# Queries of head pairs 2 to 4 projected and rotated as fillers of the attention stage

## What was changed

The first stage projects and rotates heads 0 and 1 only. It also stores the normalised query latents (`qn_spill`, 256 KB for each chunk), and its scheduler's step goes from 57 to 54. Queries of heads 2 to 7 (24 chunks, 48 heads' worth) become fillers of the attention stage: the latent and the rotary table are loaded for each chunk, TensorE projects a head in eight matmuls of 128x32, and VectorE multiplies the result straight into the query buffer. The fillers of a chunk start at least twelve slots after those of the one before, and at least two slots into the chunk two ahead of their own. There are three query buffers where there were four; the output buffer of head pair 1 shares its place with that of pair 4; the share of TensorE time that the filler rule aims at is raised by the added work. A key that may start is taken from anywhere in the list, where before only the first was.

```diff
-    STEP = 57.0
+    STEP = 54.0
...
         else:
             base = [("kv", a), ("ks", a), ("kvss", a), ("ql", j, 0), ("ql", j, 1), ("vs", a), ("qss", j), ("kv", o), ("kr", j), ("ks", o), ("kvss", o), ("qs", j, 0)]
-            for h in range(8):
-                base += [("qh", j, h)] + ([("vs", o)] if h == 1 else []) + ([("qs", j, h // 2)] if h in (3, 5, 7) else [])
+            base += [("qh", j, 0), ("vs", o), ("qh", j, 1)] + [("qs", j, u) for u in (1, 2, 3)]
...
         if final:
-            for h in range(8):
+            for h in range(2):
...
                 if b[2] == 1:
-                    add("V", ("qn", j), at(f) + 5, [("A", ("qss", j)), ("P", ("qh", j - 1, 7)) if j else None])
+                    add("V", ("qn", j), at(f) + 5, [("A", ("qss", j)), ("P", ("qh", j - 2, 1)) if j >= 2 else None, ("S", ("qn", j - 2)) if j >= 2 else None])
+                    add("S", ("qn", j), at(f) + 7, [("V", ("qn", j))])
...
+                    add("S", ("q", j), at(f) + 2, [("V", b)] + dead)
...
-    q_dram = nc.dram_tensor("q_spill", [NSL, 128, 8, 512], BF16, kind="Internal").ap()
+    q_dram = nc.dram_tensor("q_spill", [NSL, 128, 2, 512], BF16, kind="Internal").ap()
+    qn_dram = nc.dram_tensor("qn_spill", [NSL, 128, 2, 512], BF16, kind="Internal").ap()
...
-        WQ = ca.get("wq", [128, 2, 1024], BF16)
+        WQ = ca.get("wq", [128, 2, 256], BF16)
...
         RS2 = ca.get("rs2", [128, 512], F32)
+        ca.p += 1024
...
         pa = Arena(A0, B0)
-        QR = [pa.get("qr%d" % i, [128, 2, 512], BF16) for i in range(4)]
+        QR = [pa.get("qr%d" % i, [128, 2, 512], BF16) for i in range(3)]
+        QL = [pa.get("ql0", [128, 2, 512], BF16)]
...
         pb = Arena(B0, SBUF_END)
-        YT = pb.get("yt", [128, 4, TO], BF16)
+        YT = pb.get("yt", [128, 3, TO], BF16)
+        WQ2 = pb.get("wq2", [128, 2, 768], BF16)
+        TABL = pb.get("tabl", [128, 512], F32)
+        QL += [pb.get("ql1", [128, 2, 512], BF16)]
...
                 keys.append((("v", p, t), first, due + 3))
+        q_first, q_both = 0, set()
+        for m in range(NSL, 4 * NSL):
+            begin = [sidx[chunks[m - n] + (0, 0)] for n in (2, 0)]
+            q_first = max(begin[0] + 2, q_first + 14)
+            for h in range(2):
+                assert q_first < begin[1] - 9
+                keys.append((("q", m, h), q_first, min(begin[1] - 9, q_first + 8) + h))
         keys.sort(key=lambda en: (en[2], en[0][2], en[0][0]))
...
-        for part, (lo, hi, more) in enumerate(((0, cut, 5 * n_os + len(keys) - 16), (cut, NS - 20, 3 * (len(split) - n_os) + 16))):
+        for part, (lo, hi, more) in enumerate(((0, cut, 5 * n_os + len(keys) - 16 + 8 * NSL), (cut, NS - 20, 3 * (len(split) - n_os) + 16 + 24))):
...
@@ -683,21 +702,32 @@
         for k in range(NS):
...
-            urgent = any(due <= k + 2 * n + 3 for n, (en, first, due) in enumerate(keys))
+            urgent = any(due <= k + 2 * n + 3 for n, (en, first, due) in enumerate(keys[:24]))
...
+            def may_start(key):
+
+                en, at, _ = key
+                return at <= k and (en[0] != "q" or (en[1] in q_at if en[2] else en[1] - 1 in q_both and k >= q_at[en[1] - 1] + 12 or en[1] == NSL))
+
             while n_here < 3 and (debt >= 0.5 * UNIT or urgent or at_split // n_os and k >= NS - 10):
                 spare = [b for b in ready if b != open_bank and (ready[b] <= now or urgent)]
-                if keys and keys[0][1] <= k and spare and (reader <= now + 1500.0 or urgent):
-                    en, _, due = keys.pop(0)
-                    assert k <= due, (en, k, due)
+                able = [n for n, key in enumerate(keys) if may_start(key)][:1]
+                if able and spare and (reader <= now + 1500.0 or urgent):
+                    en, _, due = keys.pop(able[0])
+                    assert k <= due or en[0] == "q" and k <= sidx[chunks[en[1]] + (0, 0)] - 6, (en, k, due)
                     b = min(spare, key=lambda b: ready[b])
                     fb[en] = (b, taken[b])
                     taken[b] += 1
                     reader = max(reader, now + 1300.0) + (1400.0 if en[0] == "kn" else 700.0)
+                    if en[0] == "q":
+                        debt -= UNIT
+                        q_at[en[1]] = k
+                        if en[2]:
+                            q_both.add(en[1])
                     ready[b] = reader - LEAD
                     fill[k].append(en)
                     urgent = False
@@ -752,6 +782,11 @@
             for i in range(max(0, n - 3), n):
                 q.wait_ge(s_qd[i % 3], 16 * (i // 3 + 1))
 
...
+                elif k == "qn":
+                    j = en[1]
+                    for i in range(2):
+                        q.wait_ge(free_sem("ql", j, i), freed("ql", j, i))
+                    e.dma_start(out=qn_dram[j], in_=QN[j % 2][:]).then_inc(s_qnd[j % 2], 16)
...
+            for m in range(NSL, 4 * NSL):
+                events.append((q_at[m - 1] + 0.7 if m > NSL else 28, 0, "n", m))
...
+                elif kind == "n":
+                    jn = chunks[n][1]
+                    if n == NSL:
+                        wait_qn_stored(q, NSL)
+                    else:
+                        wait_read(q, ("q", n - 1, 1))
+                    transfer_before(last)
+                    b, r = 2 * jn // 4, 32 * (2 * jn % 4)
+                    e.dma_start(out=TABL[64:96, :], in_=tab_dram[b, 0, r:r + 32, :]).then_inc(s_tabl, 16)
+                    e.dma_start(out=TABL[96:128, :], in_=tab_dram[b, 1, r:r + 32, :]).then_inc(s_tabl, 16)
+                    if n >= NSL + 2:
+                        wait_filled(q, ("q", n - 2, 1))
+                    e.dma_start(out=QL[n % 2][:], in_=qn_dram[jn]).then_inc(s_qnl[n % 2], 16)
+                    last.append((s_qnl[n % 2], 16 * ((n - NSL) // 2 + 1)))
...
+                        m = e.matmul(bank_of(*en), lhsT=WQ[:, i, h * 128:(h + 1) * 128], rhs=QN[j % 2][:, i, :], start=(i == 0), stop=(i == 1))
...
+                elif en[0] == "q":
+                    n, h = en[1], 2 * (chunks[en[1]][0] - 1) + en[2]
+                    q.wait_ge(s_wq2, 16)
+                    q.wait_ge(s_qnl[n % 2], 16 * ((n - NSL) // 2 + 1))
+                    for i in range(2):
+                        for c in range(4):
+                            w0 = 128 * h + 32 * c
+                            m = e.matmul(b[32 * c:32 * c + 32, :], lhsT=WQ2[:, i, w0:w0 + 32], rhs=QL[n % 2][:, i, :], start=(i == 0), stop=(i == 1))
...
-                q.wait_ge(s_ql[m_ % 4], 16 * (m_ // 4 + 1))
+                if m_ < NSL:
+                    q.wait_ge(s_ql[m_ % 3], 16 * (m_ // 3 + 1))
+                else:
+                    for h in range(2):
+                        wait_read(q, ("q", m_, h))
...
+                if k == 2:
+                    wait_qn_stored(q, NSL)
...
+                elif en[0] == "q":
+                    m = en[1]
+                    pm, jm = chunks[m - 3]
+                    q.wait_ge(s_qk, sidx[(pm, jm, 1, last_slot(jm))] + 1)
+                    q.wait_ge(s_tab1, 1)
+                    q.wait_ge(s_tabl, 32 * (m - NSL + 1))
+                    q.wait_ge(s_ff[bk], n + 1)
+                    e.tensor_tensor(out=QR[m % 3][:, en[2], :], in0=b, in1=TABL[:], op=ALU.mult).then_inc(s_fr[bk], 1)
...
+            e.memset(TABL[0:64, :], 1.0).then_inc(s_tab1, 1)
...
+                if m == 3:
+                    e.dma_start(out=WQ2[:], in_=wq_in.rearrange("p (k c) -> p k c", k=2)[:, :, 256:1024]).then_inc(s_wq2, 16)
```

More of the change, by code:

```diff
@@ L214, in schedule @@
                     dead = [("P", en) for en in (("ks", o), ("kr", j), ("vs", o), ("ss", o), ("ql", j, 1))] if final and h == 1 else []
-                    add("S", ("q", m), at(f) + 2, [("V", b)] + dead)
+                    add("S", ("q", j), at(f) + 2, [("V", b)] + dead)
                 if h == 0 and j:
-                    add("S", ("tabo", j), at(f) - 10, [late if j >= 2 else None, ("V", ("qh", j - 1, 7))])
+                    add("S", ("tabo", j), at(f) - 10, [late if j >= 2 else None, ("V", ("qh", j - 1, 1))])
         gates = [gate_no(c) for c in (range(8 * j, 8 * j + 8))]
@@ L262, in schedule @@
             for k in range(4):
-                add("P", ("b", k), at(0.97) + k, [D("wkv"), ("V", ("vs", o)), ("P", ("qh", j, 7)), ("P", ("b", k - 1)) if k else None])
+                add("P", ("b", k), at(0.97) + k, [D("wkv"), ("V", ("vs", o)), ("P", ("qh", j, 1)), ("P", ("b", k - 1)) if k else None])
                 add("V", ("b", k), at(0.98) + k, [("P", ("b", k))])
@@ L528, in build @@
         s_qd = [sem("q%d_stored" % i) for i in range(3)]
+        s_qnd = [sem("q_latent%d_stored" % i) for i in range(2)]
+        s_wq2 = sem("wq_rest_loaded")
+        s_tab1 = sem("later_table_ones_set")
+        s_tabl = sem("later_table_loaded")
+        s_qnl = [sem("q_latent%d_loaded" % i) for i in range(2)]
         s_gact = sem("gate_act_step")
@@ L538, in build @@
         s_vp1 = sem("vp_ones_made")
```

(64 more changed lines are left out.)

26 lines of the change are left out of this document (15 added, 11 removed), and 2 rows, old and new, of the table WORK.

## The computation

```python
def mla_group(q_lat, kv_lat, k_rope, positions, q_a_norm, w_q_b, kv_a_norm, w_kv_b):
    q = (rmsnorm(q_lat, q_a_norm) @ w_q_b).reshape(B, S, 8, 64 + 32)
    q_nope, q_pe = q[..., :64], rope(q[..., 64:], positions)
    kv = (rmsnorm(kv_lat, kv_a_norm) @ w_kv_b).reshape(B, S, 8, 64 + 64)
    ...   # causal softmax(q_nope k_nope + q_pe k_pe) v, S = 8192

h = rmsnorm(x, norm_gain)
q_lat, kv_lat, k_rope, q_s, k_s, v_s, gate = split(h @ w_in)   # q_lat has 256 columns
y = concatenate([mla_group(...), swa_group(...)]) * silu(gate)  # 8 full heads, 8 window-128 heads
x = rmsnorm(x + y @ w_out, final_norm)
```

## Where the time went without the edit

| | |
|---|---|
| time, median of 3 runs | 1605.28 us (1602.73 to 1611.31) |
| profiled execution, span of the slowest core | 1603.7 us |
| spans of the eight cores | 1591.8 to 1603.7 us |
| busy over the span: PE, ACT, DVE, POOL | 92%, 86%, 55%, 20% |
| mean granted TensorE clock of that core | 0.979 |

### Profiler output for the unedited kernel

The page is one execution under the profiler, slowest core; times in us unless marked ns, Lnnn a source line. Parts: engine busy times, 40 slices in busy tenths (PEclk is TensorE's granted clock), DMA queues, the critical chain, the costliest instruction groups (busy, mean ns, idle before and its releaser), DMA issues.

```text
span 1603.7 us, 56014 instructions; the slowest of 8 cores (1591.8 to 1603.7 us)
## 1 busy us (share of the span) xinstructions
PE 1468.5 (92%) x22931; PEld 738.9 (46%) x22978; DVE 884.8 (55%) x1184; ACT 1385.9 (86%) x1946; POOL 316.4 (20%) x295
## 2 busy tenths in 40 slices
PE   3889999999996899999999999999999999998993
PEld 1334444444432454455555444455544454454541
DVE  6868878877967552213554122464222356566657
ACT  3588888787774899999999999999999988898992
POOL 1224454445565110000110000011000010000000
PEclk9999999999997999999999999999999999999997
DMA  7963345335215311221122222211222031334444
GB/s 184 209 202 100 111 142 155 94 91 157 71 47 124 99 42 48 92 70 62 50 55 65 74 78 62 64 43 42 78 87 78 29 88 32 130 126 155 138 155 158
DMA packets 43961, 155.95 MB, mean 97 GB/s; under 512 B 5568, under 2 KB 7232, under 8 KB 41408
## 3 DMA queue, kind: packets, MB, share of 16 engines
q1 hardware_dynamic: 41696, 144.90, 28.7%
q0 software_dynamic: 2016, 7.47, 3.1%
HBM read 106.86 MB, written 52.95 MB: 100 GB/s over the span
## 4 chain that ended last, share of the span: by engine, by line
PE 74%; DVE 9%; issue 7%; ACT 6%; DMA 2%; POOL 1%; DVEq 0%; SPq 0%; POOLq 0%; ACTq 0%
PE psx L1128 26%; PE psx L974 13%; PE psx L1154 12%; PE psx L1170 6%; PE psx L1107 5%; ACT pt L1302 5%; PE psx L1024 2%; PE psx L1035 2%; DVE rc L1563 1%; PE psx L987 1%; PE psx L1045 1%; PE psx L1004 1%; PE psx L1091 1%; PE psx L1085 1%; DVE ob L1525 1%
## 5 line engine op out<-in xcount | busy, mean ns | idle before, releaser
L1302 ACT ACTIVATE pt<-psx 128x512 bf16<-128x512 f32 (+2 forms) x1306 | 1001.7, 898 | 54.2 <-PE psx L1128 50.3
L1128 PE MATMUL psx<-qr,kt 128*32 128x512 bf16 (+3 forms) x9216 | 744.4, 365 | 17.8 <-ACT pt L1302 9.9
L1128 PEld LDWEIGHTS psx<-qr,kt 128*32 128x32 bf16 x9216 | 300.7, 95 | 345.4 <-issue 239.2
L1154 PE MATMUL psx<-pt,vp 128*32 128x512 bf16 (+3 forms) x4608 | 340.0, 362 | 5.1 <-issue 3.5
L1509 DVE TENSOR_TENSOR rr<-psx,xo 128x512 f32<-128x512 f32 x128 | 88.0, 690 | 371.8 <-PE psx L1107 370.7
L1170 PE MATMUL psx<-pt,vp 128*32 128x512 bf16 (+3 forms) x2304 | 226.8, 363 | 2.1 <-issue 2.1
L1668 POOL TENSOR_TENSOR ps<-px,eb 128x512 bf16<-128x512 f32 x128 | 169.6, 1344 | 178.2 <-ACT px L1271 153.2
L1693 POOL COPY swp<-rc 64x512 f32<-64x512 f32 x31 | 19.5, 628 | 910.2 <-DVE rc L1548 910.2
L1107 PE MATMUL psx<-wo,g 128*32 128x512 bf16 x1792 | 156.2, 383 | 14.3 <-DVE g L1536 6.7
L1154 PEld LDWEIGHTS psx<-pt,vp 128*32 128x32 bf16 x4608 | 137.3, 96 | 65.0 <-issue 9.5
L974 PE MATMUL psx<-ho,w3g 128*128 128x512 bf16 x499 | 119.4, 383 | 5.6 <-DVE qst L1435 3.9
(11 more groups left out here) (140 smaller groups left out, 1599.1 us busy)
## 6 DMA issues: line engine op xcount, KB each, us to landing
xt<-xt SPq DMA_DIRECT2D x15, 2048.0 KB, 10.6
xo<-x_own SPq DMA_DIRECT2D x32, 512.0 KB, 4.3
r_spill<-rr SPq DMA_DIRECT2D x32, 512.0 KB, 3.1
xo<-r_spill SPq DMA_DIRECT2D x32, 512.0 KB, 4.3
out<-ob SPq DMA_DIRECT2D x32, 512.0 KB, 2.9
q_spill<-qst SPq DMA_DIRECT2D x32, 256.0 KB, 4.2
g_spill<-sg SPq DMA_DIRECT2D x16, 512.0 KB, 3.9
qr<-q_spill SPq DMA_DIRECT2D x32, 256.0 KB, 3.5
```

Of the source, the lines that this page charges most:

```text
L1128: m = e.matmul(PSX[rows, o:o + 512 - c0], lhsT=KT[hh][:, k0:k0 + 32], rhs=QR[m_ % 4][:, hh, c0:512], start=True, stop=not (diag and t == 0))
L1154: m = e.matmul(bank(VB)[32 * c:32 * c + 32, c0:512], lhsT=VP[:, kbs[t], 2 * hh, 32 * half:32 * half + 32], rhs=PT[(2 * d + hh) % 5][:, t, ...
L1302: m = e.activation(out=PT[k % 5][:, part, 0:w], in_=src, func=AF.Exp)
```

## Expected

The prediction took TensorE to bound the first stage and mostly ScalarE to pace attention. 24 us gained less 11.5 us lost gives 12.5 us, so 1605.3 - 12.5 = 1592.8 us, predicted as 1593 us, range 1577 to 1614.

## Timing with the edit

Run time went up by 1.6%.

The kernel became slower. The changed kernel took 1632.0 us (median) beside 1604.6 us for the kernel before on the same chip; the ratio is 1.0156, with a 95% interval of 1.0126 to 1.0185. The profiled execution spans 1632.1 us. Executions in which part of the chip was disturbed are left out of every time and ratio from here on (with them the changed kernel's median is 1632.8 us).

What follows compares the result with a forecast made beforehand.

Steps and rivals of the forecast that it cites:

- The gain of the first stage: First stage, TensorE-paced: 21 us of projection and 6 us of waits, less about 3 us for last chunk's window attention: 24 us gained.
- The 6 us of TensorE's waits for VectorE: First stage: of 8.2 us that TensorE waits for VectorE over 56 heads, three quarters, 6 us, should go.
- The price of 0.44 us per head: End of first stage: eight matmuls, taken as four heads, in 3.53 us, so 0.44 us of TensorE per head back to back.
- The cost of the same work in attention: Attention: half of the 21 us of returning TensorE work lost, 10.5 us, plus 1 us for late query buffers: 11.5 us.
- The 1 us for late query buffers: Attention: first scores that wait for a late query buffer, 1 us more lost.
- The rival that attention is full: Attention: TensorE already full throughout, so all 21 us come back; within the slower case, slower by over 0.5% given 0.18.
- its strongest slower case: Attention: all 21 us return, in-order waits for latents, tables and VectorE at short chunks add 14 us: 1616 us; slower, 0.18.

## Afterwards

### Why the forecast of 1593 us was wrong

**The main cause.** In attention all fillers share one bank of PSUM, and a filler can start only when VectorE has read the one before it. The change makes slots urgent from the fifth slot after a query filler may start, though its chunk begins 26 to 114 slots after, and in an urgent slot a filler is placed without asking whether that bank has been read or how much VectorE has queued. TensorE, in order, stood idle 29.8 us right before the 48 query projections, the scores behind them came late, and ScalarE's idle time before exponentials rose from 54.2 to 102.2 us, and that is nearly all of the 51 us by which attention grew. The proof is in the placement alone, all work unchanged: with urgent fillers made to wait for the bank and for a short VectorE queue, the kernel took 1585.5 us (0.9902 of the kernel before, 0.9871 to 0.9933) and TensorE's idle time before query projections was 0.9 us; with due slots set by the chunk that needs the queries, 1588.0 us (0.9901) and 2.3 us. The changed kernel took 1632.0 us (1.0156).

**The gain of the first stage: right in kind, slightly too large, and with luck in its price.** The forecast was 24 us, from six of eight head projections taken out of each chunk of a TensorE-bound stage. With no query fillers at all and the other fillers in their old slots the kernel took 1583.4 us beside 1604.3, so the move out of the first stage is worth 20.9 us. The chunk period went from 55.2 to 52.2 us, but the first two chunks gained next to nothing (the third was begun at 145.2 us instead of 146.3). The 6 us of TensorE's waits for VectorE that the forecast counted as gained did not come as such: the idle time before query projections went from 8.2 to 1.0 us, and that before the sums of squares from 1.0 to 8.9. The price of 0.44 us per head was read off a row of eight matmuls in 3.53 us and called four heads, but that is 0.88 us per head. The granted clock was 0.50 in that stretch; the next row of that line in the same chain, at a granted clock of 1.00, has four matmuls, two heads, in 0.88 us. So 0.44 us is right by luck: the half clock had doubled the time of the row, and dividing it by eight matmuls instead of four heads halved it again. These are the next row of the chain (start us, us, what) and the window of that stretch, both of the kernel before (us, busy of PE, PEld, DVE, ACT, POOL, PEclk, DMA share, GB/s):

```profile
488.86 0.88 PE psx L1024 x4
```

```profile
484.60:488.30 3.70, 3.70 (x10) 1.35 (x10) 3.10 (x5) 2.42 (x5) 3.61 (x4) 0.50 0.04 12
```

**The cost of the same work in attention: right in kind, had the fillers been placed well, and too large.** The forecast lost 11.5 us there: half of 21 us of TensorE time and 1 us of late buffers. With late due slots the fillers cost 4.6 us against the kernel without them (1588.0 and 1583.4). The 1 us for late query buffers doesn't show in that kernel's trace, where the scores waited for ScalarE (7.4 us) and for no query. Its total is 5 us under the forecast of 1593, and near it partly because a gain 3 us too high and a cost 7 us too high offset each other. Most of the added 21 us of TensorE does fit where ScalarE sets the pace. The rival that attention is full was too dark: with 90 slots filled on a spent balance, but none of the query fillers on an unread bank, the kernel still took only 1585.5 us.

**The step that failed: waits for the filler bank were left out of the sum.** The forecast priced work, 0.44 us of TensorE and 0.68 us of VectorE per head, and had waits for VectorE only in its strongest slower case, 14 us together with those for latents and tables, at the short chunks. Attention grew by 51 us, not 11.5. The wait of a filler isn't the work of its reader but everything that VectorE has queued ahead of it: at 1431 us a read of 0.68 us was preceded by output blocks of 2.48 us and 4.3 us of normalisation, TensorE waited 6 us and ScalarE 7 us. Nor are the waits only at short chunks: in one of the longest chunks TensorE waited 2.3 us before a query projection, at 1255 us, and it waited 1 us at 661 us, in the second longest.

**What could have been seen before.** The diff said it: a due slot of `min(begin[1] - 9, q_first + 8)`, where `urgent` overrides every test of the placement rule. The rule is plain arithmetic, and worked out it gives 83 urgent slots with fillers instead of 8, and 44 fillers begun on a bank not yet expected to be read instead of 6. The forecast says nothing of due slots, and so did not follow what one does when it comes near.

**Second-order parts.** The query keys and the raised share also shift the other fillers: without a single query filler, but with the others where the change puts them, the kernel took 1590.3 us beside 1583.4 with them in their old slots, 6.9 us. When urgent fillers respected the balance but not the bank and its reader, the kernel took 1613.2 us (1.0071, 1.0053 to 1.0088), with 16.7 us idle before query projections; so ignoring the bank and its reader costs about 28 us against the placement that respects them (1613.2 and 1585.5), while ignoring the balance alone costs nothing that shows. Ignoring the balance on top of the bank costs another 14 to 19 us (ratios of 1.0156 and 1.0071, medians of 1632.0 and 1613.2, measured on two occasions). Ten of these are read from the traces: waits for the read of a pair's first head right before its second rose from 3.2 to 13.4 us. The rest was not isolated. Whether it is the unread bank or VectorE's longer queue that must be respected wasn't separated either, as both tests were put back together.

**The clock.** The waits also cost clock. Behind the 6 us gap the granted clock was 0.57 over 6.5 us, which is mostly the lower level of 1.2 GHz. In the middle of attention (560 to 1540 us) the changed kernel's core spent 20.5 us at the lower level, in five stretches, of which three begin within 1.5 us of the end of a wait before a query projection (of 3.3, 2.3 and 6.0 us); with the bank respected it was 3.4 us. At half rate 17 us more is at most 8.5 us of the loss; over the whole of attention it was 26.2 against 16.5 us, 5 us by the same rate. The Trainium skill, in "TensorE: Matmul & The Clock Gate", section "HAM oscillation — how this bites in real kernels", describes matmuls that restart throttled after TensorE has waited, there for DMAs; the trace agrees, with a granted clock of 0.57 behind a wait of 6.0 us for VectorE.

**What the two parts leave open.** From first to last exponential the changed kernel took 1114.4 us and the one with the bank respected 1068.4, 46 us less. Of these, 28.9 are the idle time before query projections (29.8 and 0.9) and 5 to 8.5 the clock. Waits before the output projection's fillers for the read of the one before (`rr`) rose by 4.3 us (7.4 and 11.7). The remaining 4 to 8 us were not isolated.

The Trainium skill, in "Perfetto Trace Analysis", section "Optimizing Tensor Performance", asks that independent matmul groups rotate through different PSUM banks so that the read of one overlaps the next group. This kernel's fillers have one bank, as scores, products and sums hold the other seven, and the 29.8 us show what it costs to crowd them there. With the bank respected, spacing alone left 0.9 us of this wait.

### What to carry to other kernels

When work is moved into the gaps of an in-order engine, price the wait for its output buffer, and not only the work: how far apart the fillers stand, and what the reading engine has queued ahead of the read. Look for the flag that overrides the tests of the placement, count how often a change sets it, and give a filler the latest due slot its consumer allows. A single wait on the engine that feeds the pace-setting one stops everything behind it.

### What was not expected of the hardware

TensorE in attention had more room than its busy time suggests. It shows 95 to 99 us of 100 busy in the windows from 600 to 1300 us before the change, a busy time that includes the modelled ends of overlapping matmuls. Yet 48 more head projections, 21 us by the 0.43 us from one start to the next, cost 4.6 us in all when well placed (1588.0 us with due slots near the chunk, 1583.4 with no query fillers).
